# Conv taps as rounded hi and lo products, u formed from PSUM, and Newton steps for the head norm roots

**Profile.** The page is one execution under the profiler, slowest core; times in us unless marked ns, Lnnn a source line. Parts: engine busy times, 40 slices in busy tenths (PEclk is TensorE's granted clock), DMA queues, the critical chain, the costliest instruction groups (busy, mean ns, idle before and its releaser), DMA issues.

```text
span 1435.3 us, 18643 instructions
## 1 busy us (share of the span) xinstructions
PE 1414.0 (99%) x6612; PEld 1168.5 (81%) x6615; DVE 1134.2 (79%) x832; ACT 936.9 (65%) x788; POOL 34.2 (2%) x79
## 2 busy tenths in 40 slices
PE   7999999999999999999999999999999999999997
PEld 5878888888878888888888888888888888888886
DVE  5766544446667988988998898889889889889987
ACT  5635344444546777777777777777777777777775
POOL 2011000001010000000000000000000000000000
PEclk9999999999999999999999999999999999999999
DMA  9525555555533999999999999999999999999993
GB/s 344 193 89 201 181 199 180 175 194 181 176 116 120 372 375 373 353 365 386 334 344 389 366 346 378 360 357 356 375 365 361 358 356 357 372 377 370 353 370 129
DMA packets 185270, 428.64 MB, mean 299 GB/s; under 512 B 8144, under 2 KB 10240, under 8 KB 185216
## 3 DMA queue, kind: packets, MB, share of 16 engines
q1 hardware_dynamic: 184688, 425.79, 82.1%
q0 software_dynamic: 432, 2.10, 0.4%
q10 hardware_dynamic: 96, 0.02, 0.0%
HBM read 426.84 MB, written 1.05 MB: 298 GB/s over the span
## 4 chain that ended last, share of the span: by engine, by line
PE 94%; DVE 2%; ACT 1%; DMA 1%; issue 1%; POOL 1%; SPq 0%; DVEq 0%; ACTq 0%; POOLq 0%
PE ps L1306 29%; PE ps L1308 29%; PE ps L1307 29%; PE ps L1553 2%; DMA raw<-in_w_in 1%; DVE lo L281 1%; PE ps L1326 1%; PE ps L1678 0%; PE ps L1679 0%; PE ps L1560 0%; PE ps L1422 0%; POOL rstd_h L466 0%; PE ps L1652 0%; PE ps L1651 0%; ACT hi L276 0%
## 5 line engine op out<-in xcount | busy, mean ns | idle before, releaser
L281 DVE TENSOR_TENSOR lo<-raw,hi 128x2048 fp32r<-128x2048 f32 x402 | 915.1, 2289 | 215.5 <-ACT hi L276 215.3
L276 ACT CAST hi<-raw 128x2048 fp32r<-128x2048 f32 x402 | 770.5, 1917 | 315.0 <-PE ps L1308 313.0
L1306 PE MATMUL ps<-hi,xT_hi 128*128 128x512 f32 (+1 forms) x896 | 352.1, 393 | 3.2 <-DVE lo L925 2.3
L1308 PE MATMUL ps<-hi,xT_lo 128*128 128x512 f32 (+1 forms) x896 | 346.5, 387 | 0.0
L1307 PE MATMUL ps<-lo,xT_hi 128*128 128x512 f32 (+1 forms) x896 | 346.0, 386 | 0.0
L1306 PE MATMUL ps<-hi,hT_hi 128*128 128x512 f32 x536 | 208.7, 389 | 0.0
L1307 PE MATMUL ps<-lo,hT_hi 128*128 128x512 f32 x536 | 208.6, 389 | 0.0
L1308 PE MATMUL ps<-hi,hT_lo 128*128 128x512 f32 x536 | 208.5, 389 | 0.0
L1306 PEld LDWEIGHTS ps<-hi,xT_hi 128*128 128x128 f32 x896 | 168.8, 188 | 38.0 <-DVE lo L925 2.7
L1308 PEld LDWEIGHTS ps<-hi,xT_lo 128*128 128x128 f32 x896 | 168.7, 188 | 34.7
L1307 PEld LDWEIGHTS ps<-lo,xT_hi 128*128 128x128 f32 x896 | 169.0, 189 | 32.8 <-issue 0.5
(11 more groups left out here) (231 smaller groups left out, 726.4 us busy)
## 6 DMA issues: line engine op xcount, KB each, us to landing
raw<-in_moe_w_gate SPq DMA_DIRECT2D x112, 1024.0 KB, 6.3
raw<-in_moe_w_up SPq DMA_DIRECT2D x112, 1024.0 KB, 6.8
raw<-in_moe_w_down SPq DMA_DIRECT2D x112, 1024.0 KB, 5.8
raw<-in_w_in SPq DMA_DIRECT2D x17, 1024.0 KB, 6.1
raw<-in_dense_w_gate SPq DMA_DIRECT2D x14, 1024.0 KB, 5.1
raw<-in_dense_w_up SPq DMA_DIRECT2D x14, 1024.0 KB, 5.1
raw<-in_dense_w_down SPq DMA_DIRECT2D x14, 1024.0 KB, 4.7
raw<-in_w_out SPq DMA_DIRECT2D x8, 1024.0 KB, 5.0
```

The costliest lines, as they stand in the source:

```text
L276: act.copy(hi[s % SPLIT][:], raw[s % RAW][:]).then_inc(s_hi, 1)
L281: dve.tensor_tensor(lo[s % SPLIT][:], raw[s % RAW][:], hi[s % SPLIT][:].bitcast(F32), ALU.subtract).then_inc(s_lo, 1)
L1306: pe.matmul(out_ap, a_hi, b_hi, start=start, stop=False, **kw)
L1308: return pe.matmul(out_ap, a_lo, b_hi, start=False, stop=stop, **kw)
```

**Starting point.**

| what | before |
|---|---|
| median of 3 runs | 1437.0 us (1436.93 to 1437.2) |
| time of the profiled execution | 1437.02 us |
| its span | 1435.3 us |
| TensorE busy | 1414.0 us (99%) |
| VectorE busy | 1134.2 us (79%) |
| ScalarE busy | 936.9 us (65%) |
| GpSimd busy | 34.2 us (2%) |
| chain that ended last | PE 94%, DVE 2%, ACT 1%, DMA 1%, issue 1%, POOL 1% |
| mean granted clock | 0.997 |

**Computes.**

```python
def causal_depthwise_conv(u, w):
    S = u.shape[1]
    up = jnp.pad(u, ((0, 0), (CONV_K - 1, 0), (0, 0)))
    y = w[0] * up[:, 0:S]
    for i in range(1, CONV_K):
        y = y + w[i] * up[:, i:i + S]
    return y

def hybrid_mixer(h, cos, sin, w_in, sinks, conv_w, head_norm_w, w_out):
    proj = h @ w_in
    ...
    attn = sliding_window_attention(q, k, v, sinks)
    gate_b, gate_c, hc = proj[..., V_END:CB_END], proj[..., CB_END:CC_END], proj[..., CC_END:]
    conv = gate_b * causal_depthwise_conv(gate_c * hc, conv_w)
    y = jnp.concatenate([attn, conv], axis=-1).reshape(B, S, N_MIX_HEADS, HEAD_DIM)
    y = rms_norm(y, head_norm_w.reshape(N_MIX_HEADS, HEAD_DIM)).reshape(B, S, MIX_WIDTH)
    return y @ w_out
```

**Patch.** The two shifted taps are split into a hi part (ScalarE) and a lo part (VectorE) and multiplied by a rounded copy of `later`, twelve fp32r products for eight float32 ones. The unshifted tap no longer goes through TensorE: VectorE adds it to the sum. u is formed straight from PSUM on VectorE instead of from ScalarE's copy of the chunk. The roots of the head norms are three Newton steps on VectorE in place of GpSimd's pow. ScalarE takes the fourth copy of turned probabilities and the scaled copy of the last chunk; gating and squares go by row tile; two places where VectorE splits weight units move. New tiles lie over scores and probabilities that are no longer needed.

```diff
@@ -108,8 +108,18 @@
         qT = sb("qT", [P, N_Q // 2, S], at=mixer_region)
         kT = sb("kT", [P, N_KV, S], at=mixer_region)
 
-        sc = [sb("sc0", [P, 2, 4, P], at=mixer_region), sb("sc1", [P, 2, 4, 2 * P], at=mixer_region)]
-        pT = sb("pT", [P, 3 * N_Q, P], at=mixer_region)
+        sc0_region = ExitStack()
+        sc0 = sb("sc0", [P, 2, 4, P], at=sc0_region)
+        sc0_region.close()
+        tap1_hi = sb("tap1_hi", [P, T, CW], F32R, at=mixer_region)
+        sc = [sc0, sb("sc1", [P, 2, 4, 2 * P], at=mixer_region)]
+        pT_region = ExitStack()
+        pT = sb("pT", [P, 3 * N_Q, P], at=pT_region)
+        pT_region.close()
+        tap1_lo = sb("tap1_lo", [P, T, CW], F32R, at=mixer_region)
+        tap0_hi = sb("tap0_hi", [P, T, CW], F32R, at=mixer_region)
+        tap0_lo = sb("tap0_lo", [P, T, CW], F32R, at=mixer_region)
+        taps_hi, taps_lo = [tap1_hi, tap0_hi], [tap1_lo, tap0_lo]
         tap1 = sb("tap1", [P, T, CW], at=mixer_region)
         taps = [tap1[:], qT[:].rearrange("p a s -> p (a s)").rearrange("p (t c) -> p t c", t=T)]
         conv_row = sb("conv_row", [P, CONV_K, CW], at=mixer_region)
...
@@ -461,10 +472,6 @@
                 pool.dma_start(conv_row[:], conv_w[l].unsqueeze(0).partition_broadcast(P)).then_inc(s_conv, 16)
                 if l == 0:
                     pool.dma_start(w_row[:], final_norm_w.unsqueeze(0).partition_broadcast(P)).then_inc(s_wrow, 16)
-                for i, heads in enumerate((slice(0, N_Q), slice(N_Q, NH))):
-                    pool.wait_ge(s_hvar, 2 * l + i + 1)
-                    pool.tensor_tensor(rstd_h[:, :, heads], var_h[:, :, heads], half_neg_h[:], ALU.pow
-                                       ).then_inc(s_hrstd, 1)
                 rsqrt(2 * l + 1)
 
             for t in range(T):
...
@@ -605,17 +612,27 @@
                 ahead(base + 10)
                 probs_out(0)
                 probs_out(2)
-                copy_out(3)
                 probs_out(4)
+                probs_out(5)
                 ahead(base + 11)
 
+                act.wait_ge(s_tap, 2 * l + 1)
+                act.copy(tap1_hi[:], taps[0]).then_inc(s_tap_hi, 1)
                 for i, t in enumerate((1, 0)):
                     act.wait_ge(s_o, T * l + i + 1)
                     act.activation(squared[:, t, 0:AW], ps[:, 4 + t, :], ACT.Square).then_inc(s_hsq, 1)
+                act.wait_ge(s_tap, 2 * l + 2)
+                act.copy(tap0_hi[:], taps[1]).then_inc(s_tap_hi, 1)
+                act.wait_ge(s_used, base + B2_UNIT + 1)
+                for t in range(T):
+                    last = act.mul(proj[:, t, B2_AT:B2_AT + B2_WIDTH], ps[:, 0, t * B2_WIDTH:(t + 1) * B2_WIDTH],
+                                   rstd[:, t:t + 1])
+                last.then_inc(s_last, 1)
                 turn_hi(3 * l + 1, range(2))
                 ahead(base + 12)
-                act.wait_ge(s_gated, l + 1)
-                act.activation(squared[:, :, AW:D], xn[:, :, AW:D], ACT.Square).then_inc(s_hsq, 1)
+                for t in range(T):
+                    act.wait_ge(s_gated, T * l + t + 1)
+                    act.activation(squared[:, t, AW:D], xn[:, t, AW:D], ACT.Square).then_inc(s_hsq, 1)
                 ahead(base + 13)
                 turn_hi(3 * l + 1, range(2, 4))
                 ahead(base + MIX_UNITS + 1)
...
@@ -904,11 +921,16 @@
                     xs = x_sb[:, t, n * CH:(n + 1) * CH]
                     dve.tensor_tensor(xs, ps[:, bank + stride * t, :], xs, ALU.add).then_inc(s_added, 1)
 
-            def head_rsqrt(i, heads):
-
-                dve.tensor_scalar(var_h[:, :, heads], ssq_h[:, :, heads], 1.0 / HEAD, EPS, ALU.mult,
-                                  ALU.add).then_inc(s_hvar, 1)
-                dve.wait_ge(s_hrstd, i + 1)
+            def head_rsqrt(heads):
+
+                v, r, n = var_h[:, :, heads], rstd_h[:, :, heads], newton[:, :, heads]
+                link(dve.tensor_scalar(v, ssq_h[:, :, heads], 1.0 / HEAD, EPS, ALU.mult, ALU.add))
+                link(dve.tensor_scalar(r.bitcast(I32), v.bitcast(I32), -0.5, float(0x5f3759df), ALU.mult, ALU.add))
+                for _ in range(3):
+
+                    link(dve.tensor_tensor(n, r, r, ALU.mult))
+                    link(dve.scalar_tensor_tensor(n, n, -0.5, v, ALU.mult, ALU.mult))
+                    link(dve.scalar_tensor_tensor(r, n, 1.5, r, ALU.add, ALU.mult))
 
             def by_head(dst, src, scale):
                 src, dst = (a.rearrange("p t (h d) -> p t h d", d=HEAD) for a in (src, dst))
...
@@ -930,7 +952,7 @@
                     ahead(3)
                     rope_tables()
                 ahead(base + 6)
-                dve.wait_ge(s_pjo, 4 * l + 2)
+                dve.wait_ge(s_pjo, 3 * l + 2)
                 dve.wait_ge(s_trig, 1)
                 for t in range(T):
                     if t:
...
@@ -938,6 +960,8 @@
                     rope(l, t)
                 ahead(base + 7)
                 if l == 0:
+                    dve.wait_ge(s_const, 3)
+                    dve.tensor_copy(later_r[:], later[:]).then_inc(s_later, 1)
                     cols = norm_cols[:, K * (2 * L + 1):K * (2 * L + 2)]
                     dve.tensor_tensor(router_w_normed[:], router[:], cols.unsqueeze(2).to_broadcast([P, K, E]),
                                       ALU.mult)
...
@@ -960,50 +984,56 @@
                 link(dve.tensor_tensor(den[:], row_sum[:], sink_e[:], ALU.add))
                 link(dve.reciprocal(rden[:], den[:]))
                 link(dve.tensor_tensor(den[:], rden[:], rden[:], ALU.mult))
-                for g in (1, 3, 5):
-                    if g == 5:
-                        ahead(base + 10)
+                for g in (1, 3):
                     dve.wait_ge(s_pT, 6 * l + g + 1)
-                    if g < 4:
-                        dve.tensor_copy(pT_two[:, 2 * (g % 2):2 * (g % 2) + 2, g // 2, :],
-                                        ps[:, 4 + g, :]).then_inc(s_pTD, 1)
-                    else:
-                        dve.tensor_copy(pT_own[:, :, g - 4, :], ps[:, g - 4, :]).then_inc(s_pTD, 1)
-
-                dve.wait_ge(s_pjo, 4 * l + 4)
+                    dve.tensor_copy(pT_two[:, 2 * (g % 2):2 * (g % 2) + 2, g // 2, :],
+                                    ps[:, 4 + g, :]).then_inc(s_pTD, 1)
+                ahead(base + 10)
+
+                dve.wait_ge(s_pjo, 3 * l + 3)
                 dve.wait_ge(s_conv, 16 * (l + 1))
+                dve.wait_ge(s_used, base + CHUNK_UNIT[3][1] + 1)
                 u, hc = proj[:, :, C0:C0 + CW], proj[:, :, H0:H0 + CW]
-                link(dve.tensor_tensor(u, u, hc, ALU.mult))
-                for i, v in ((2, hc), (1, taps[0]), (0, taps[1])):
-                    dve.tensor_tensor(v, u, conv_row[:, i, :].unsqueeze(1).to_broadcast([P, T, CW]),
-                                      ALU.mult).then_inc(s_tap, 1)
-
+                for t in range(T):
+                    last = dve.scalar_tensor_tensor(u[:, t, :], ps[:, CHUNK_BANK[3][t], :], rstd[:, t:t + 1],
+                                                    u[:, t, :], ALU.mult, ALU.mult)
+                link(last)
+
+                def tap(i, v):
+                    return dve.tensor_tensor(v, u, conv_row[:, i, :].unsqueeze(1).to_broadcast([P, T, CW]), ALU.mult)
+
+                tap(1, taps[0]).then_inc(s_tap, 1)
+                tap(0, taps[1]).then_inc(s_tap, 1)
                 attn, conv = slice(0, N_Q), slice(N_Q, NH)
-                for i, t in enumerate((1, 0)):
-                    dve.wait_ge(s_hsq, 3 * l + i + 1)
-                    last = dve.tensor_reduce(ssq_h[:, t, attn], squared[:, t, 0:AW].rearrange(
+
+                def head_sums(n, t, heads, cols):
+                    dve.wait_ge(s_hsq, 4 * l + n)
+                    return dve.tensor_reduce(ssq_h[:, t, heads], squared[:, t, cols].rearrange(
                         "p (h d) -> p h d", d=HEAD), AX, ALU.add)
-                link(last)
+
+                ahead(base + 11)
+                head_sums(1, 1, attn, slice(0, AW))
+                link(head_sums(2, 0, attn, slice(0, AW)))
                 link(dve.tensor_tensor(ssq_h[:, :, attn], ssq_h[:, :, attn], den[:], ALU.mult))
-                head_rsqrt(2 * l, attn)
+                head_rsqrt(attn)
                 link(dve.tensor_tensor(rden[:], rden[:], rstd_h[:, :, attn], ALU.mult))
                 by_head(xn[:, :, 0:AW], ps[:, 4:4 + T, :], rden[:]).then_inc(s_xn, 1)
-                dve.wait_ge(s_used, base + B2_UNIT + 1)
-                for t in range(T):
-                    last = dve.tensor_scalar(proj[:, t, B2_AT:B2_AT + B2_WIDTH],
-                                             ps[:, 0, t * B2_WIDTH:(t + 1) * B2_WIDTH], rstd[:, t:t + 1], None,
-                                             ALU.mult)
-                last.then_inc(s_last, 1)
+                for i in range(2):
+                    dve.wait_ge(s_tap_hi, 2 * l + i + 1)
```

(51 more changed lines are left out.)

**Forecast.** TensorE, busy 99% of the span, was taken to bound the kernel. Of 4.2 us a layer saved, waits and a lo split give part back, leaving about 2.5 a layer, 5 in all: 1432.0 us, range 1428.0 to 1435.5.

**Outcome.** Run time went down by 0.59%.

The changed kernel takes 1429.12 us, the median of 4 runs (1427.74 to 1429.81), against 1437.1 us (1436.93 to 1437.84, 4 runs) before: a ratio of 0.9941 with a 95% interval of 0.9928 to 0.9954, 8.0 us faster.

The account below looks back on a forecast made before the run.

Parts of the forecast that it names:

- the shorter root: Head norm root: 2.95 us on GpSimd with two hand-overs becomes eleven linked VectorE operations and a hand-over, 2.4 us.
- 4.2 us a layer off the convolution's sum: TensorE's convolution products: eight float32 ones, 6.9 us a layer, become twelve of rounded operands, about 2.7 us.
- The wait at the attention turn: TensorE's 0.6 us wait for the attention head norm was to stay about as it is.
- the one at the second turn: TensorE could start the second turn near 91.6 us, but VectorE's remaining work gets there near 93.1.
- late lo split: VectorE's lo split moved ahead of the last turned parts was to cost another 0.3 us.
- The rival of a longer time: Both turns delayed over 2.1 us each per layer, all 4.2 us eaten, 1438.5 us; no chance of its own given.
- a lo split ahead of the head sums: On VectorE, a 2.3 us split eats what forming u from PSUM and one tap less gain there.
- The eleven steps: Root on VectorE: eleven linked operations at 0.17 us and a hand-over, about 0.22 us each.
- start of the w_out products: After VectorE's two lo taps and turned lo parts, the first w_out product starts near 83.8 us instead of 87.75.
- VectorE's tail: Before the second turn VectorE still does the unshifted tap, four gating operations, sums, Newton steps and a 1.22 us scaling.

**Why the prediction was right, and where it was too low.**

**Main cause.** TensorE had 6.9 us a layer of float32 products in the convolution's sum, on the chain that sets the end, and now has twelve fp32r products every 0.23 us, 2.8 us. With the float32 sum put back alone, the kernel took 1436.19 us, 0.9989 of before, where the changed one takes 1429.12 us, 0.9941 of before. Not all that comes back with the float32 sum is the sum's alone: of the 3.10 us by which it lengthens the mixer of layer 0, 2.08 are, and 1.02 are given only by the shorter sum and the shorter root together. The prediction took 4.2 us a layer off the convolution's sum for the source, and the traces show 4.1: 1.7 us are the two products of the unshifted tap that TensorE no longer takes, and 2.4 the six of the shifted taps, 5.2 us, that became twelve, 2.8 us. No run separates these two. One float32 product of 512 columns takes 0.86 us here and an fp32r one 0.23, 3.7 times less, so that two products for one leave a gain. The Trainium skill, "FP8 and Floating Point Precision", section "TensorE Precision Notes", says that true float32 takes four passes through the array; by that rule the ratio would be near 4, and the trace about agrees.

**The direction and the time.** Forecast were 1432.0 us and 5 us of gain, with 1428.0 to 1435.5 as the range; measured were 1429.1 us and 8.0 us. The range held, near its fast end, but the sum was 3 us short: 2.5 us were to remain of each layer's 4.2, and 4.14 and 4.15 remained. Three terms were mis-sized, all the same way. The wait at the attention turn (the transpose of the attention columns) was to stay at 0.6 us and vanished; the one at the second turn (of the convolution columns, amid the second unit of w_out) was to be 1.5 us and was 0.4; a late lo split (VectorE's lo part of a weight unit, now taken ahead of the last turned parts) was to cost 0.3 us and cost 0.2. That what remained equals what the sum saved is chance: 0.6 us of old wait went, and 0.4 and 0.2 us came. The rival of a longer time, both turns over 2.1 us later in each layer, did not come: counted from the turn of the probabilities they came 0.6 and 4.4 us earlier.

**The wait at the attention turn.** It was expected to stay about 0.6 us, because a lo split now stands in front of the head sums; it vanished. That a lo split ahead of the head sums would eat what VectorE gains on u and on one tap was right: the sums start 6.07 us after the turn of the probabilities (72.24 - 66.17) and did 6.18 us after it before (73.40 - 67.22). But it set the split against these gains alone and left the shorter root out, though by its own figures, 2.95 us against 2.4, the root comes 0.55 us sooner, which is nearly the whole wait. The root was mis-sized besides. From the variance to the use of the root it took 3.24 us on GpSimd and takes 2.31 in Newton steps, 0.93 us less: the 2.95 us were called the root with its two hand-overs and are GpSimd's own time alone. The eleven steps were counted rightly. Each linked step on 128x16 takes 0.17 us and the next starts 0.21 after it, for 0.22 forecast. A VectorE operation of 1024 elements a row takes 1.22 us, so about 0.15 of the 0.17 us do not depend on the size, an estimate from these two. The Trainium skill, "VectorE: DVE Perf Modes", section "The TRN2 errata — SBUF-src ops pay a fixed extra latency per instruction", says that instructions that read SBUF pay a fixed extra time each, and the trace agrees.

**The second turn.** It was forecast 2.85 us earlier than before (93.1 for 95.95), with TensorE waiting 1.5 us for VectorE, from 91.6. By the forecast's own start of the w_out products at 83.8 us and the 8.2 us of the 36 of them ahead of this turn, TensorE would have come to it at 92.0, and the wait would have been 1.1; the forecast time does not rest on this. Counted from the turn of the probabilities it came 4.37 us earlier (24.36 for 28.73), with a wait of 0.4 us. That VectorE's tail would set this turn was right: its lo part, unshifted tap, gating, sums and Newton steps form the chain into it. Of the 1.5 us by which the turn beat its forecast, 1.0 lie ahead of the first w_out product: it began about 15.6 us after the turn of the probabilities, and by the forecast 16.6. The scaling with the first root, from which VectorE goes on to the lo taps, was 0.9 us sooner than before. The other 0.5 us lie in VectorE's steps behind that point. The forecast did not list them one by one, so which was too long is not known; the two lo taps take 1.22 us each and start 1.13 us apart.

**The late lo split.** It was to cost 0.3 us; the chain shows a step of 0.42 us before the third w_out unit, at 94.34 us, in place of 0.24, so 0.2.

**What the prediction did not see.** Sum and root do not add. With the old sum the second root has slack, so taking the roots with GpSimd's pow instead of Newton steps costs 0.8 us a layer; with the short sum both roots reach the path and pow costs 1.8. With the pow put back alone, the kernel took 1432.38 us, 0.9966 of before, and with float32 sum and pow both put back 1437.2 us, 0.9997 of before. Thus of 4.14 us in layer 0, the sum alone gives 2.08, the root alone 0.82, the pair together 1.02 more, and all other edits 0.22.

**What the change did not do.** The rest of the kernel passed the gain on: the dense part took 283.48 us in both traces and the experts 944.7. In the two profiled executions 1.05 us more were won before TensorE meets anything of the change, and 1.54 us lost around the routing, where TensorE ran at 1.2 GHz for 6.8 us instead of 3.4. Neither is shown to be the change's: the kernel before, traced again, had the 6.8 us too, as had the three kernels with parts put back, and it reached the mixer's last probabilities 0.78 us sooner than in its first trace. The step down to 1.2 GHz came 6.7 to 8.8 us after the first turn for the routing in the six traces, while TensorE took the router's products of eight columns or what follows them. The Trainium skill, "TensorE: Matmul & The Clock Gate", section "What's actually happening", says that the clock's own timing is not tied to the kernel's, so that the moment of a step shifts from run to run; the six traces agree.

**What to carry to other kernels.**

Where TensorE sets the pace, look for plain float32 products among fp32r ones: here two fp32r products cost about half of the float32 one that they replace (0.46 us for 0.86), if the split is finished on the other engines before TensorE comes to them. Look also for products with the identity that another engine can take as an addition. When a stretch of TensorE is cut, the side chains beside it (here a norm's root on another engine) lose the slack that hid them; shorten them in the same change, and price them by the time from the last input to the first use, hand-overs included. Undoing two edits singly and together tells what each is worth and what only the pair gives.

**What the runs showed of the hardware beyond that.**

The same program, traced twice, spent 3.4 and 6.8 us at 1.2 GHz around the routing, worth 1.6 us of the span, and four traces of its variants spent 6.8: a difference of that size between two single traces says nothing until the clock of the windows has been read. A pow of 128x16 on GpSimd takes 2.9 us, more than eleven dependent VectorE instructions of the same shape with their links (2.3 us). A turn of eight blocks whose rows VectorE finished only just before it shows 1.06 us in the chain, one whose rows had long been there 0.87: late rows cost 0.2 us more than the idle time that the list of waits has for them. In the kernel before, the second turn shows 1.06 us and no wait is listed for it, its rows being written at 95.80 us and the turn starting at 95.95.
